# Queries of the next pair projected beside a pair's sliding attention, merge gates whole between pairs

## What was changed

Only pair 0's queries are projected before the attention. The queries of pair c + 1 are projected beside pair c, in the places that a gate had; between the pairs stand gates alone (9; 10 and 11; 12 and 13; 14), and gate 15 is projected beside the last pair. The gates between the pairs leave through a tile of their own, `kept`, not through the tile that the attention's output uses. Copying out of what was projected beside a pair, and the cosine product on GpSimd, move with it.

```diff
-M2_FIRST, M2_BEFORE, M2_BESIDE = 9, (9, 11, 13, 15), (10, 12, 14)
+M2_FIRST, M2_BEFORE, M2_BESIDE = 9, ((9,), (10, 11), (12, 13), (14,)), (15,)
...
+        def beside_kept(job, half):
+
+            if job[0] == "m2":
+                return ("gate_kept", job[1], half)
+            return ("raw_copied", *job) if half else ("raw_copied", *job, "first half")
...
+            project_at(("swq", 0), [("raw_copied", "swq", 0)], 1)
+            turn_values("swv", 0, 0)
             for c in range(4):
-                project_at(("swq", c), [("raw_copied", "swq", c)], 0 if c else 1, last if c else None)
-                if c == 0:
-                    turn_values("swv", 0, 0)
-                first = ("m2", M2_BEFORE[c])
-                claim(first, [("m2_sigmoid", M2_BEFORE[c])], 1)
-                part_of(first, range(1))
-                rotate2(("swq", c), 0)
-                part_of(first, range(1, 6))
+                for i, m in enumerate(M2_BEFORE[c]):
+                    job, final = ("m2", m), i == len(M2_BEFORE[c]) - 1
+                    at = 1 if final else 0
+                    claim(job, [("m2_sigmoid", m)], at)
+                    if i == 0:
+                        part_of(job, range(1))
+                        rotate2(("swq", c), 1 - at)
+                        part_of(job, range(1, 3))
+                        if c:
+                            turn_back(last)
+                    part_of(job, range(0 if i else 3, 6 if final else KC))
                 for e in (("q_stacked", "swq", c), ("k_split", "swk", 0)):
                     pe.wait_ge(*S.at(*e))
...
-                last = attention([u for u in units_b["s"] if u["c"] == c], before_swa, M2_BESIDE[c] if c < 3 else None)
+                last = attention([u for u in units_b["s"] if u["c"] == c], before_swa,
+                                 ("swq", c + 1) if c < 3 else ("m2", M2_BESIDE[0]))
...
             for c in range(4):
-                biased("swq", c, SWQ0, 3, "raw_copied", [("k_split", "swk", 0)] if c == 0 else [("q_stacked", "swq", c - 1)])
+                if c == 0:
+                    biased("swq", 0, SWQ0, 3, "raw_copied", [("k_split", "swk", 0)])
                 split_q2("swq", c, tm[:, 2, :], [("roped", "swq", c)])
-
-                gate_m2(M2_BEFORE[c], (c + 1) % 2, (f"attn_out{(c + 1) % 2}", 3 + c) if c else ("v_ready", "swv", 0))
+                for m in M2_BEFORE[c]:
+                    act.wait_ge(*S.at("projected", ("m2", m)))
+                    if m >= 11:
+                        act.wait_ge(*S.at(f"m2_out{m % 2}", m - 2))
+                    act.activation(kept[:, m % 2, :], ps2(psum_of[("m2", m)]), ACT.Sigmoid,
+                                   bias=b_in2[:, MG2 // P + m:MG2 // P + m + 1]).then_inc(*S.inc("m2_sigmoid", m))
+                    act.wait_ge(*S.at("m2_sigmoid", m))
+                    act.dma_start(gb_d[m - 8][:, 0:SEQ], kept[:, m % 2, :]).then_inc(*S.dma(f"m2_out{m % 2}", m))
+                    after(("m2", m))
...
+                def keep_beside(k):
+
+                    job = ("swq", c + 1) if c < 3 else ("m2", M2_BESIDE[0])
+                    to, column = (tm[:, 3, :], SWQ0 // P + c + 1) if c < 3 else (kept[:, 1, :], MG2 // P + M2_BESIDE[0])
                     if k in (13, 15):
                         i = k // 15
...
+                        act.wait_ge(*S.at("projected", job))
+                        act.wait_ge(*(S.at("q_stacked", "swq", c) if c < 3 else S.at("m2_out1", 13)))
+                        act.activation(to[:, i * BANK:(i + 1) * BANK], big[i][:, 2 * BANK:3 * BANK], ACT.Identity,
+                                       bias=b_in2[:, column:column + 1]).then_inc(*S.inc(*beside_kept(job, i)))
+                    elif k == 17:
+                        if c == 3:
+                            act.wait_ge(*S.at(*beside_kept(job, 1)))
+                            act.dma_start(gb_d[job[1] - 8][:, 0:SEQ], to).then_inc(*S.dma("m2_out1", job[1]))
+                        after(job)
+
+                def between(k):
+                    keep_beside(k)
+                    if c == 3:
+                        split_branch(k)
+
+                act_attention(act, [u for u in units_b["s"] if u["c"] == c], between)
...
-            for c in range(4):
+            def cosines(c):
                 after(("swq", c))
                 times_cos(("swq", c), tm[:, 2, 0:SEQ], tm[:, 3, 0:SEQ], trig2[:, 0, :],
                           [("raw_copied", "swq", c), ("q_stacked", "swq", c - 1) if c else ("k_split", "swk", 0)])
-                for m in M2_BEFORE[c:c + 1] + M2_BESIDE[c:c + 1]:
+
+            cosines(0)
+            for c in range(4):
+                for m in M2_BEFORE[c]:
                     after(("m2", m))
                 if c < 3:
+                    cosines(c + 1)
                     store(f"attn_out{c % 2}", (4 + c,), at_d[4 + c], tm[:, c % 2, 0:SEQ],
                           [("gated", "s", c, 1)])
...
+            after(("m2", M2_BESIDE[0]))
+
```

More of the change, by code:

```diff
@@ L168, in program @@
         rows_b, PT_b, Ob_b, kept = over(x_at, [("rows_b", [P, 4, 5 * P], F32), ("PT_b", [P, 2, 5, P], F32),
-                                          ("Ob_b", [P, 2, 4 * P], F32), ("kept", [P, SEQ], F32)])
+                                          ("Ob_b", [P, 2, 4 * P], F32), ("kept", [P, 2, SEQ], F32)])
         rows_a, PT_a, meta_p, meta_pt, Ob_a, gated_a, meta_v, meta_q, mask0 = over(x_at, [
@@ L307, in program @@
             loads.append((("swq", c), *wsrc(w2, 0, SWQ0 + c * P, P, 8)))
-            for m in M2_BEFORE[c:c + 1] + M2_BESIDE[c:c + 1]:
+            for m in M2_BEFORE[c] + (M2_BESIDE if c == 3 else ()):
                 loads.append((("m2", m), *wsrc(w2, 0, MG2 + m * P, P, 8)))
@@ L754, in attention @@
                     if beside is not None and k in BESIDE_FROM:
-                        mm = products(("m2", beside), hi_lo(H), pieces2, None, [BESIDE_FROM.index(k)],
+                        mm = products(beside, hi_lo(H), pieces2, None, [BESIDE_FROM.index(k)],
                                       lambda o, width: big[o // BANK][:, 2 * BANK:3 * BANK])
                         if k == BESIDE_FROM[-1]:
-                            mm.then_inc(*S.inc("projected", ("m2", beside)))
+                            mm.then_inc(*S.inc("projected", beside))
                 free[0] = [("masked", *units[-1]["key"])]
@@ L763, in attention @@
                     for s in range(2):
-                        free[s].append(("gate_kept", beside, s))
+                        free[s].append(beside_kept(beside, s))
                 return units[-1]
@@ L1158, in before_swa @@
                     if k in (0, 1):
-                        part_of(first, [6 + k])
+                        part_of(job, [6 + k])
                     elif k == 3 and c == 0:
                         pe.wait_ge(*S.at("v_ready", "swv", 0))
-                last = attention([u for u in units_b["s"] if u["c"] == c], before_swa, M2_BESIDE[c] if c < 3 else None)
+                last = attention([u for u in units_b["s"] if u["c"] == c], before_swa,
+                                 ("swq", c + 1) if c < 3 else ("m2", M2_BESIDE[0]))
             turn[0] = 0
@@ L1696, in split_branch @@
                         split_hi("branches_hi", (b,), H[:, 0, b, 0:SEQ], tm[:, 2 + b % 2, 0:SEQ], [(f"attn_in{b % 2}", b)])
-                def keep_gate(k):
-                    m = M2_BESIDE[c]
+                def keep_beside(k):
+                    job = ("swq", c + 1) if c < 3 else ("m2", M2_BESIDE[0])
+                    to, column = (tm[:, 3, :], SWQ0 // P + c + 1) if c < 3 else (kept[:, 1, :], MG2 // P + M2_BESIDE[0])
                     if k in (13, 15):
                         i = k // 15
[L1703 to L1713, removed]
+                        act.wait_ge(*S.at("projected", job))
[12 more added lines that the diff above has]
+                act_attention(act, [u for u in units_b["s"] if u["c"] == c], between)
             split_hi("branches_hi", (7,), H[:, 0, 7, 0:SEQ], tm[:, 1, 0:SEQ], [("gated", "s", 3, 1)])
@@ L2055, in _ @@
                          else [("branches_lo", n - 2)])
+            after(("m2", M2_BESIDE[0]))
             def load_gate_b(n):
                 load(f"mix2_in{n % 2}", ("b", n), tm[:, 2 + n % 2, 0:SEQ], gb_d[n][:, 0:SEQ],
-                     [("mixed", 2, n - 2)] if n >= 2 else [("branches_lo", 6 - n), ("m2_out0", 15), ("m2_out1", 13), ("kept_out", 14)])
+                     [("mixed", 2, n - 2)] if n >= 2 else [("branches_lo", 6 - n), ("m2_out0", 14), ("m2_out1", 15)])
             def load_gate_a(n):
@@ L2569, in place_free @@
                 k = c + (4 if kind == "s" else 0)
-                return ([(f"attn_out{k % 2}", k - 2)] if k >= 2 else []) + \
-                    ([(f"m2_out{k % 2}", M2_BEFORE[k - 5])] if k >= 5 else [])
+                return [(f"attn_out{k % 2}", k - 2)] if k >= 2 else []
             for c in range(4):
```

## The computation

```python
proj = h @ w_in[l] + b_in[l]
qa, ka, va, qb, kb, vb, ga, gb = jnp.split(proj, IN_SPLITS, axis=-1)
qb = partial_rotary(qb.reshape(B, S, SWA_Q_HEADS, HEAD_DIM), pos)     # 8 heads of 64
kb = partial_rotary(kb.reshape(B, S, SWA_KV_HEADS, HEAD_DIM), pos)    # 2 heads of 64
y_na = neighbourhood_attention(qa, ka, va, na_rpb[l]) @ w_branch_na[l]
y_swa = windowed_gqa_with_sink(qb, kb, vb, swa_sink[l]) @ w_branch_swa[l]
mixed = jax.nn.sigmoid(ga) * y_na + jax.nn.sigmoid(gb) * y_swa
attn_out = mixed @ w_out[l] + b_out[l]
```

## The kernel as it stood

| what | value |
|---|---|
| time, median of 3 runs (lowest to highest) | 3490.18 us (3487.72 to 3490.66) |
| profiled execution's own time / its span | 3484.2 us / 3482.4 us |
| TensorE matmuls busy | 3266.4 us (94%) |
| TensorE weight loads, beside them | 2854.7 us (82%) |
| VectorE / ScalarE / GpSimd busy | 51% / 35% / 34% |
| mean granted TensorE clock | 0.972 of full speed |

### One profiled run, no edit

One profiled execution on the slowest core, in us unless ns is written; L12 is line 12 of the kernel. 1 busy time (PEld: TensorE's weight loads), 2 busy tenths in 40 slices (PEclk: granted clock), 3 DMA queues, 4 the chain that ended last, 5 costly groups with the idle time before them and its releaser, 6 DMA issues. The chain is left out here.

```text
span 3482.4 us, 43824 instructions
## 1 busy us (share of the span) xinstructions
PE 3266.4 (94%) x17544; PEld 2854.7 (82%) x17544; DVE 1759.2 (51%) x2950; ACT 1218.6 (35%) x1847; POOL 1180.2 (34%) x844
## 2 busy tenths in 40 slices
PE   7899989998998999999998999989899899999997
PEld 6789989988887899999875788777787688888885
DVE  5579999553356799985435044433334321000014
ACT  5552211452265421225414154444423422222222
POOL 4316432115332373311343342311452433333232
PEclk9999999999999999999998999999999899999998
DMA  5111233104310112220141411111332111111111
GB/s 157 27 30 43 60 90 96 53 1 157 108 61 25 37 46 77 86 79 16 65 143 33 169 41 46 37 55 34 104 131 84 43 48 49 49 49 45 47 49 55
DMA packets 292159, 228.52 MB, mean 66 GB/s; under 512 B 37351, under 2 KB 266390, under 8 KB 291574
## 3 DMA queue, kind: packets, MB, share of 16 engines
q1 hardware_dynamic: 264278, 122.38, 13.0%
q0 software_dynamic: 21920, 82.13, 6.3%
q10 hardware_dynamic: 5760, 21.22, 1.5%
HBM read 175.31 MB, written 52.16 MB: 65 GB/s over the span
## 5 line engine op out<-in xcount | busy, mean ns | idle before, releaser
L670 PE MATMUL big<-H,wsp 128*128 128x348 f32 (+3 forms) x9600 | 1905.9, 358 | 70.7 <-POOL H L1786 25.1
L670 PEld LDWEIGHTS big<-H,wsp 128*128 128x128 f32 (+1 forms) x9600 | 1666.0, 191 | 277.1 <-issue 41.4
L1786 POOL TENSOR_TENSOR wsp<-raw,wsp 128x1024 fp32r<-128x1024 f32 (+2 forms) x246 | 542.8, 2207 | 1524.1 <-ACT wsp L1234 1513.4
L670 PE MATMUL big<-SP,wsp 128*128 128x512 f32 x1920 | 452.1, 396 | 0.0
L670 PEld LDWEIGHTS big<-SP,wsp 128*128 128x128 f32 x1920 | 360.3, 188 | 89.8 <-issue 0.7
L1234 ACT ACTIVATE wsp<-raw 128x1024 fp32r<-128x1024 f32 (+2 forms) x246 | 238.1, 968 | 516.3 <-PE big L670 369.2
L2473 DVE MAX8 top<-SC 128x8 f32<-128x272 f32 (+6 forms) x448 | 369.4, 825 | 0.0
L2479 DVE MATCH_REPLACE8 SC<-top,SC 128x272 f32<-128x272 f32 (+6 forms) x448 | 366.0, 817 | 0.0
L2633 DVE TENSOR_TENSOR X<-X,big 128x1024 f32<-128x1024 f32 (+1 forms) x26 | 29.6, 1139 | 478.1 <-PE big L670 478.1
L819 PE MATMUL small<-V,PT_a 128*128 128x64 f32 x1152 | 146.5, 272 | 0.1
L1282 ACT ACTIVATE rows_a<-rows_a,head_min 128x1040 f32<-128x1040 f32 (+8 forms) x130 | 101.6, 782 | 123.9 <-DVE head_min L2224 123.8
(11 more groups left out here) (316 smaller groups left out, 3590.4 us busy)
## 6 DMA issues: line engine op xcount, KB each, us to landing
raw<-in_w_in SPq DMA_DIRECT2D x108, 512.0 KB, 3.8
raw<-in_w_ff SPq DMA_DIRECT2D x64, 512.0 KB, 4.0
raw<-in_w_out SPq DMA_DIRECT2D x24, 512.0 KB, 5.3
gate_b_scratch<-tm POOLq DMA_DIRECT2D x16, 522.0 KB, 3.9
gate_a_scratch<-tm ACTq DMA_DIRECT2D x16, 522.0 KB, 2.8
tm<-gate_a_scratch POOLq DMA_DIRECT2D x16, 522.0 KB, 3.9
tm<-gate_b_scratch POOLq DMA_DIRECT2D x16, 522.0 KB, 4.7
tm<-xT_scratch POOLq DMA_DIRECT2D x16, 522.0 KB, 5.0
```

The costliest lines, as they stand in the source:

```text
L670: mm = pe.matmul(dst(o, width), w[wp][:, k, 0:cols], rhs(xp, k)[:, t0:t0 + width], start=(k == 0 and i == 0), stop=(k == rows - 1 and i == 2))
L1786: pool.tensor_tensor(dst, src, hi.bitcast(F32), ALU.subtract).then_inc(*S.inc(name, *key))
```

## Timing with the edit

Run time stayed within half a per cent, down by 0.46%.

The changed kernel took 3475.86 us (median of 4 runs, 3471.68 to 3479.47) against 3490.42 us (4 runs, 3487.72 to 3491.24): 14.56 us less, ratio 0.9954 with a 95% interval of 0.9942 to 0.9966. Measured again, with 5 runs against 17 of the kernel before, it took 3475.37 against 3488.45 us, ratio 0.9962 (0.9950 to 0.9975). It is faster by some 0.4%, clear of the scatter.

What follows compares the result with a forecast made beforehand. TensorE's path was taken to bound this stretch, so savings there reach the end. The terms -5.9 - 11.5 + 1.2 + 2.5 sum to -13.7 us, forecasting 3476.5 us, 3469 to 3484 in 8 of 10.

Steps and rivals of the forecast that it cites:

- Waits before pairs 2 and 3: TensorE's waits for stacked queries, 2.94 us before each of these pairs, were both to go: -5.9 us.
- The way to pair 4: Between pairs 3 and 4 on TensorE: eight chunks fewer, -11.5 us; query wait 2.6 in place of 1.43, +1.2.
- Pair 4: The last pair, taking in the last gate's chunks on TensorE, was to stretch by only some 2.5 us.
- room: TensorE work in 30 us: 29.60 in the third pair with a gate beside it, 24.31 in the fourth without.
- The waits for the first exponents, at each pair's third step: TensorE's waits of about 4 us at each pair's third step were to stay.
- The slow ending: ScalarE falls behind in pair 4, which stretches by 11.5 and 10 more, query wait by 4: 3497 us; slower 0.05.

## Review

### Why the prediction held in its sum, and where a term was off

**The main cause.** The queries of a pair reach TensorE before it needs them. Before the change TensorE stood 2.94 us before pairs 2 and 3 each and 1.43 before pair 4, waiting for rotated and stacked queries, because GpSimd's product with the cosine came behind a split of weights (2.36 us long before pairs 2 and 3, 1.25 before pair 4), and VectorE's product with the sine waits for it. With the queries projected a pair earlier, the cosine product ends 3.1 us before VectorE begins. Two runs show it from both sides, in the stretch that the change touches, from the rotation of the keys to the mixing behind pair 4 (each kernel was traced twice). With the early queries and gate 15 left between the pairs, this stretch took 260.20 us against 269.32 and 269.20 before, 9.1 us of the 10.1 to 12.2 that the whole change saves there. With gate 15 moved beside pair 4 and each pair's queries still projected right before it, the kernel gained nothing: 3490.47 against 3486.75 us.

**Waits before pairs 2 and 3: said -5.9 us, measured -6.6** (from the end of a pair to the next, 24.97 to 21.70 and 21.68 us). Right, and by the stated mechanism: putting the cosine product ahead of the weight split in the old kernel, and changing nothing else, cut the same waits from 2.94 to 0.47 us and the time from 3488.45 to 3481.52. It follows as well that about half of the gain was to be had from exchanging two calls.

**The way to pair 4: said -11.5 for eight chunks fewer and +1.2 for a longer wait, measured -10.1** (23.44 to 13.33 us). Right to 0.2 us, and the wait that was put at 2.6 us measured 2.60 (both parts of that estimate, the queries after 13 us against 10.4 us of work, measured 0.3 us more). Its cause was named right: VectorE must first copy out the last block, which TensorE turns back only after three chunks. With the turning back two chunks earlier the wait was gone, and the kernel took 3467.51 us against 3475.37.

**Pair 4: said +2.5 us, measured +4.8 and +4.0.** This term was mis-sized. Pair 4 went from 37.83 to 42.62 us (37.65 to 41.66 in the second traces). It took in eight chunks, some 11.5 us by the rate that the prediction read (36 matmuls in 8.62 us), so 6.7 to 7.5 us of them went into idle time and slow matmuls, not 9. The rows say where, if pair 4 is cut at its first transposes, where TensorE waits for the first exponents, and at the turning back of its first block.

The middle part grew in both traces, from 22.21 to 25.95 us and from 21.99 to 25.96. That is what pair 3's middle takes with chunks beside it in the changed kernel, 25.96 and 25.69 us: ScalarE's splits of the branches, which only pair 4 has, show no cost as long as chunks stand beside them. The last part stayed long, 7.29 and 7.85 us (7.79 and 7.82 before) where pair 3's takes 5.83: no chunk is left there, and in the first trace TensorE idled 0.45 and 1.19 us (1.01 us before the change). So part of what was counted as room lay where no chunk came.

The first part took in one chunk for nothing in the second trace (7.84 to 7.85 us, as the wait for the exponents fell) and grew in the first (7.83 to 9.38). There the chunk behind the 2.60 us wait took 2.77 us; in the second trace, behind the same wait, 1.57 (the first trace's row, then the second's):

```profile
2453.91 2.77 PE L676 MATMUL big<-H,wsp 128*128 128x512 f32 x6
...
2454.98 1.57 PE L676 MATMUL big<-H,wsp 128*128 128x512 f32 x6
```

A wait costs more than its length when the clock falls with it, as in the first trace, and the prediction counted the length alone.

**The waits for the first exponents, at each pair's third step,** were said to stay at about 4 us. They were 3.3 us in pairs 1 to 3 before, and stayed so; only pair 4's was over 4, and it fell from 4.30 to 2.92, filled by a chunk.

**The sum.** -13.7 us was said, and the medians fell by 14.6 and by 13.1. But the stretch that the change touches fell by only 10.1 and 12.2 us in the traces: pair 4 was put 1.5 to 2.3 us too low, and in the first trace pair 1 grew by 1.55 us, which no term foresaw. From the end of the stretch to the end of the span it is 968.8 us before and 968.4 after, so the difference doesn't lie there. Ahead of the stretch the code is the same, and the stretch began anywhere from 2244.3 to 2253.0 us in the traces of these kernels. That scatter is large enough for the difference, and the second measurement's 95% interval, a ratio of 0.9950 to 0.9975 or some 9 to 17 us, holds both stretches' savings; what the cause is stays open. The agreement of forecast and time to 1 us is in part luck.

**The slow ending,** put at 3497 us if ScalarE fell behind and pair 4 grew by 21.5 us, did not come; pair 4 grew by 4.0 to 4.8. Its sum holds only if the wait for the queries becomes 4 us; if it grows by 4, as it was written, the terms give 3498.

### What to carry to other kernels

When an engine waits for a chain over several engines, look first at the order within each program: an urgent operation that stands behind one that nobody needs yet is a wait, and an exchange of two calls may be the cheapest cure. Filling idle time in one stage with work from another pays only if what that work covered there is no longer waited for: here the move alone gained nothing, and with the inputs made ready earlier the same move gained 3 to 4 us. After such a move, follow the chain's new start: here it was the copying out of the block before, and turning that block back two chunks earlier was worth 3.3 to 4.3 us more in the traces.

### What the hardware showed that was not expected

VectorE waited for GpSimd inside an instruction. The sum of two 128 x 8 tiles before the last block's scaling took 0.17 us before the change (at 2377.17 us, 0.47 us before GpSimd's weight split began), and 1.57 after, where GpSimd was at that split from 2439.59 to 2441.98; with the cosine product ahead, the add of the rotary halves took 2.10 us, 1.23 elsewhere. VectorE after:

```profile
2440.43 1.57 DVE L2215 TENSOR_TENSOR head_sum<-head_sum,sink_sum 128x8 f32<-128x8 f32 x1 [0.96 <-PE small L739]
```

and with the cosine product ahead in the kernel before:

```profile
2398.29 2.10 DVE L2587 TENSOR_TENSOR tm<-tm 128x1024 f32<-128x1024 f32 x1
```

Both read two operands from SBUF, and the first ended at 2442.00 us, 0.02 after the split. In the second case GpSimd was at a split from 2396.89 to 2399.30 us; the product with the sine, which reads one operand from PSUM, took its usual 1.23 us beside it (from 2397.03). The 0.87 us more lie on the queries' chain, where 0.47 us of wait were left before that pair; that the wait would be gone without them is not tested. The Trainium skill, "SBUF — State Buffer", section "SBUF: two separate sides", says that a VectorE instruction with two SBUF inputs and a GpSimd instruction that reads SBUF take a port pair in turns, each for its whole length; these rows agree.

The clock of TensorE fell behind some waits of about 3 us. There the same two logits matmuls took 0.99 us where they take 0.59, and in the changed kernel's first trace the granted clock in the first 10 us of pair 4, which hold waits of 2.60 and 2.92 us, was 0.83 against 0.95 in the rest of it (the column before the last two):

```profile
2453.53:2463.46 9.93, 7.00 (x26) 5.61 (x27) 1.09 (x5) 4.24 (x8) 2.31 (x3) 0.83 0.14 56
2463.46:2496.15 32.69, 30.98 (x204) 27.91 (x203) 15.46 (x50) 22.70 (x56) 18.66 (x12) 0.95 0.41 137
```

Where it falls differs between executions. Behind the wait of 3.3 us in pair 1 the granted clock was 0.50, the lower level of 1.2 GHz, for the 6 us from 2284 us in one trace of the changed kernel, and 0.77 over the 6 us from 2287 us, at the same place, in the other; pair 1 took 41.26 and 39.74 us. The Trainium skill, "TensorE: Matmul & The Clock Gate", section "What's actually happening", has the clock set to one of two levels, 1.2 or 2.4 GHz, by how busy the engine has been; the lower clock behind idle time agrees with that.
